# Expert down weights gathered as f32 and cast on the way, instead of cast ahead

### What is the reference?

```python
h = h + merged @ w_mix_out[l]                      # mixing
h = h + memory_cross_attention(rms_norm(h, ...), ...)
h = h + hierarchical_moe(rms_norm(h, ...), ...)

def expert_block(args):
    xb, e = args
    gu = xb @ w_gu[e]                              # w_gu[e]: 2048 x 1024
    g, u = gu[:, :D_EXPERT], gu[:, D_EXPERT:]
    return (jax.nn.silu(g) * u) @ w_dn[e]          # w_dn[e]: 512 x 2048
```

### Which lines change?

The bf16 copy of the down weights is dropped. The experts' stage gathers the down weights from the f32 input, and the transfer casts them to bf16 as it writes the slot. The casts ahead are the 128 of the gate and up weights; they are issued by the end of the gated merge (21 in the attention core instead of 32, 45 in the merge), and none in the mixing stage. The separate semaphore and bounds for the last two experts go.

```diff
-    def precast(self, n, after=None, val=0):
+    def precast(self, n):
 
         pool, I = self.pool, self.I
-        if val > 0 and self.n_precast < 6 * NPRE:
-            pool.wait_ge(after, val)
         for _ in range(n):
-            if self.n_precast >= 6 * NPRE:
+            if self.n_precast >= 4 * NE:
                 return
-            ex, m = divmod(self.n_precast, 6)
+            ex, m = divmod(self.n_precast, 4)
             self.n_precast += 1
...
+            r0 = ex * 128 + 32 * m
+            pool.dma_start(out=self.wguB[r0:r0 + 32, :].rearrange("a (b c) -> (a b) c", c=2048),
+                           in_=I['w_gu'][r0:r0 + 32, :].rearrange("a (b c) -> (a b) c", c=2048)).then_inc(self.s_wB[ex // 8], 16)
...
                                        op=ALU.mult).then_inc(diag_d, 1)
-                self.precast(2)
+                self.precast(2 if j % 3 == 1 else 1)
...
             for j in range(KC):
-                if j < KC - 1:
-                    self.precast(3)
+                self.precast(3)
...
             for pi in range(NP):
-                if pi < NP - 1:
-                    for u in range(6):
-                        self.precast(1, pe_mix, 8 * pi + u + 3)
-                else:
-                    self.precast(6 * NPRE, pe_mix, 4 * NT)
                 if pi > 1:
                     pool_scatter(pi - 2)
...
         def load_dn(i):
+
             s = i % NSL
-            rows, last = ((NE - NLATE) * 128, w_early) if i < NE - NLATE else (NE * 128, w_last)
-            pool.indirect_dma_start(out=wdn[:, s * LDN:(s + 1) * LDN], out_offset=None, in_=self.wdnB[0:rows, :],
+            pool.indirect_dma_start(out=wdn[:, s * LDN:(s + 1) * LDN], out_offset=None, in_=I['w_dn'][:, :],
                                     in_offset=bass.IndirectOffsetOnAxis(ap=widx[:, i:i + 1], axis=0),
-                                    bounds_check=last, oob_is_err=False).then_inc(wdn_loaded[s], 16)
+                                    bounds_check=w_last, oob_is_err=False).then_inc(wdn_loaded[s], 16)
```

More of the change, by code:

```diff
@@ L41 @@
 NP = NT // 2
-NLATE = 2
 NEGM = -30000.0
-NPRE = NE
 RING = 5
@@ L123, in build @@
         self.wguB = self.dscratch("wguB", [NE * 128, KC * 2 * DE], BF16)
-        self.wdnB = self.dscratch("wdnB", [NE * 128, FC * D], BF16)
         self.hnS = self.dscratch("hnS", [T, D], BF16)
@@ L130, in build @@
         self.s_stage = self.sem('stage')
-        self.s_wB = self.sems('wB', 5)
+        self.s_wB = self.sems('wB', 4)
         self.s_tab_init = self.sem('tab_init')
@@ L226, in ring_wait @@
         return self.wr[i % RING]
-    def precast(self, n, after=None, val=0):
+    def precast(self, n):
         pool, I = self.pool, self.I
-        if val > 0 and self.n_precast < 6 * NPRE:
-            pool.wait_ge(after, val)
         for _ in range(n):
-            if self.n_precast >= 6 * NPRE:
+            if self.n_precast >= 4 * NE:
                 return
-            ex, m = divmod(self.n_precast, 6)
+            ex, m = divmod(self.n_precast, 4)
             self.n_precast += 1
[L238 to L241, removed]
-            else:
-                r0, dst, src = ex * 128 + 64 * (m - 4), self.wdnB, I['w_dn']
-                pool.dma_start(out=dst[r0:r0 + 64, :].rearrange("a (b c) -> (a b) c", c=2048),
-                               in_=src[r0:r0 + 64, :].rearrange("a (b c) -> (a b) c", c=2048)).then_inc(self.s_wB[ex // 8 if ex < NE - NLATE else 4], 16)
+            r0 = ex * 128 + 32 * m
+            pool.dma_start(out=self.wguB[r0:r0 + 32, :].rearrange("a (b c) -> (a b) c", c=2048),
+                           in_=I['w_gu'][r0:r0 + 32, :].rearrange("a (b c) -> (a b) c", c=2048)).then_inc(self.s_wB[ex // 8], 16)
     def stage_a(self, es):
@@ L470, in pool_prog @@
             for c in range(8):
-                self.precast(5, taps, 4 * c)
+                if c > 0:
+                    pool.wait_ge(taps, 4 * c)
+                self.precast(5)
                 self.ring_to(2 * c + RING + 2)
@@ L1755, in map_dve @@
             assert step(cp(out=toki[:], in_=w0[:])) == S_TOK
-        w_early, w_last, t_last, y_last = pool.to_reg((NE - NLATE) * 128 - 1), pool.to_reg(NE * 128 - 1), pool.to_reg(T - 1), pool.to_reg(2 * T - 1)
+        w_last, t_last, y_last = pool.to_reg(NE * 128 - 1), pool.to_reg(T - 1), pool.to_reg(2 * T - 1)
         def load_gu(i):
             s = i % NSL
-            rows, last = ((NE - NLATE) * 128, w_early) if i < NE - NLATE else (NE * 128, w_last)
-            pool.indirect_dma_start(out=wgu[:, s * LGU:(s + 1) * LGU], out_offset=None, in_=self.wguB[0:rows, :],
+            pool.indirect_dma_start(out=wgu[:, s * LGU:(s + 1) * LGU], out_offset=None, in_=self.wguB[:, :],
                                     in_offset=bass.IndirectOffsetOnAxis(ap=widx[:, i:i + 1], axis=0),
-                                    bounds_check=last, oob_is_err=False).then_inc(wgu_loaded[s], 16)
+                                    bounds_check=w_last, oob_is_err=False).then_inc(wgu_loaded[s], 16)
         def load_dn(i):
             s = i % NSL
-            rows, last = ((NE - NLATE) * 128, w_early) if i < NE - NLATE else (NE * 128, w_last)
-            pool.indirect_dma_start(out=wdn[:, s * LDN:(s + 1) * LDN], out_offset=None, in_=self.wdnB[0:rows, :],
+            pool.indirect_dma_start(out=wdn[:, s * LDN:(s + 1) * LDN], out_offset=None, in_=I['w_dn'][:, :],
                                     in_offset=bass.IndirectOffsetOnAxis(ap=widx[:, i:i + 1], axis=0),
-                                    bounds_check=last, oob_is_err=False).then_inc(wdn_loaded[s], 16)
+                                    bounds_check=w_last, oob_is_err=False).then_inc(wdn_loaded[s], 16)
         def load_x(i):
@@ L1786, in pool_prog @@
             for k in range(4):
-                pool.wait_ge(self.s_wB[k], 768 if k < 3 else 96 * (8 - NLATE))
+                pool.wait_ge(self.s_wB[k], 16 * 4 * NE // 4)
             pool.dma_start(out=wgu[:, 0:LGU], in_=self.wguB[0:128, :]).then_inc(wgu_loaded[0], 16)
-            pool.dma_start(out=wdn[:, 0:LDN], in_=self.wdnB[0:128, :]).then_inc(wdn_loaded[0], 16)
+            pool.dma_start(out=wdn[:, 0:LDN], in_=I['w_dn'][0:128, :]).then_inc(wdn_loaded[0], 16)
             pool.memset(tokT[:], BIG).then_inc(prep, 1)
@@ L1809, in pool_prog @@
             for k in range(NPOS):
-                if k + 2 == NE - NLATE:
-                    pool.wait_ge(self.s_wB[4], 96 * NLATE)
                 if 3 <= k + 2 < NPOS:
```

### Where does the old version spend its time?

The page is one execution under the profiler, slowest core; times in us unless marked ns, Lnnn a source line. Parts: engine busy times, 40 slices in busy tenths (PEclk is TensorE's granted clock), DMA queues, the critical chain, the costliest instruction groups (busy, mean ns, idle before and its releaser), DMA issues.

```text
span 3834.3 us, 43098 instructions; the slowest of 8 cores (3778.3 to 3834.3 us)
## 1 busy us (share of the span) xinstructions
PE 2849.1 (74%) x14854; PEld 1408.9 (37%) x14854; DVE 1126.1 (29%) x1553; ACT 856.5 (22%) x1673; POOL 591.8 (15%) x701
## 2 busy tenths in 40 slices
PE   3899994985568999999567476666149998989820
PEld 2344441532223444444323243334124444444410
DVE  5211114235541111111123233335123333333334
ACT  5000015455540111111132122223001111111100
POOL 0000000012221212112000000000022332222210
PEclk9999997986669999999788788877569999999965
DMA  8899999669999999996999999978877878988878
GB/s 224 100 113 107 115 112 103 105 88 107 112 111 134 127 123 134 126 123 97 203 135 155 113 109 122 136 113 103 84 273 244 291 248 288 331 322 299 276 241 304
DMA packets 97720, 637.62 MB, mean 166 GB/s; under 512 B 27479, under 2 KB 43991, under 8 KB 71264
## 3 DMA queue, kind: packets, MB, share of 16 engines
q0 software_dynamic: 63984, 522.34, 75.9%
q1 hardware_dynamic: 33536, 112.54, 12.8%
HBM read 1024.30 MB, written 284.97 MB: 341 GB/s over the span
## 4 chain that ended last, share of the span: by engine, by line
PE 52%; DMA 23%; ACT 7%; DVE 7%; another core or an unknown queue 6%; issue 5%; DVEq 0%; POOL 0%; SPq 0%; ACTq 0%; POOLq 0%
DMA s_wgu<-wguB,s_widx 10%; PE p_psC L497 6%; PE p_psG L938 6%; PE p_psG L933 5%; PE p_psGt L1848 4%; PE p_psUp L1848 4%; DMA y<-s_htH 3%; PE p_psQ L674 3%; ACT s_P L827 3%; PE p_psYa L946 3%; PE p_psYc L943 3%; PE p_psA L483 3%; PE p_psB L488 3%; PE p_psY L1863 2%
## 5 line engine op out<-in xcount | busy, mean ns | idle before, releaser
L1156 PE MATMUL p_PM<-s_wmix,s_mgt 128*128 128x512 bf16 x1024 | 260.3, 413 | 210.0 <-DMA s_mgt<-mergedS 89.5
L1848 PE MATMUL p_psGt<-s_wgu,s_XeT 128*128 x1008 | 257.6, 414 | 80.3 <-DMA s_wgu<-wguB,s_widx 73.6
L938 PE MATMUL p_psG<-s_xnT,s_wr 128*128 128x512 bf16 x1024 | 233.5, 381 | 10.6 <-DMA s_wr<-w_ring 10.6
L933 PE MATMUL p_psG<-s_xnT,s_wr 128*128 128x512 bf16 x1024 | 233.2, 381 | 1.6 <-DVEq L93 1.6
L1156 PEld LDWEIGHTS p_PM<-s_wmix,s_mgt 128*128 128x128 bf16 x1024 | 104.8, 105 | 343.7 <-issue 253.4
L1863 PE MATMUL p_psY<-s_wdn,s_actT 128*128 x1008 | 227.9, 379 | 1.1 <-ACT s_actT L1910 1.1
L1848 PE MATMUL p_psUp<-s_wgu,s_XeT 128*128 x1008 | 227.8, 379 | 0.0
L497 PE MATMUL p_psC<-s_u,s_diag 128*128 128x512 bf16 x992 | 215.8, 378 | 14.8 <-DVE s_u L527 14.8
L964 DVE TENSOR_TENSOR s_s<-p_psYc,s_s 128x512 f32<-128x512 f32 x64 | 44.3, 691 | 524.1 <-PE p_psYc L943 524.1
L1931 DVE TENSOR_TENSOR s_hact<-p_psUp,s_sg 128x512 bf16<-128x512 f32 x63 | 43.6, 692 | 521.9 <-PE p_psUp L1848 521.9
L1848 PEld LDWEIGHTS p_psGt<-s_wgu,s_XeT 128*128 128x128 bf16 x1008 | 104.2, 105 | 209.6 <-issue 123.9
(11 more groups left out here) (294 smaller groups left out, 4137.8 us busy)
## 6 DMA issues: line engine op xcount, KB each, us to landing
wguB<-w_gu POOLq DMA_DIRECT2D x128, 1024.0 KB, 25.8
wdnB<-w_dn POOLq DMA_DIRECT2D x64, 1024.0 KB, 23.5
s_wr<-w_ring POOLq DMA_DIRECT2D x82, 512.0 KB, 14.8
s_xtA<-x SPq DMA_DIRECT2D x16, 1024.0 KB, 8.3
s_htH<-h2S SPq DMA_DIRECT2D x16, 1024.0 KB, 6.6
y<-s_htH SPq DMA_DIRECT2D x16, 1024.0 KB, 9.5
s_hxD<-x SPq DMA_DIRECT2D x9, 1024.0 KB, 47.6
h2S<-s_hxD SPq DMA_DIRECT2D x9, 1024.0 KB, 61.8
```

The costliest lines, as they stand in the source:

```text
L933: m = pe.matmul(psG0[nb][:], wg0[:, kc, :], xnT[:, kc, ns], start=(kc == 0), stop=(kc == KC - 1))
L938: m = pe.matmul(psG1[nb][:], wg1[:, kc, :], xnT[:, kc, ns], start=(kc == 0), stop=(kc == KC - 1))
L1156: m = pe.matmul(PM[n % 2][:], mgt[t % 2][:, kc, :], wmix[cg][:, kc, :], start=(kc == 0), stop=(kc == KC - 1))
L1848: m = pe.matmul(ps[:], XeT[i % 2][:, kc, :], wgu8[:, bass.ds(off + 2 * (kc * 2 * DE + o), 2 * DE)].bitcast(BF16), start=(kc == 0), stop=(k ...
```

### How fast was the old version?

| | us |
|---|---|
| time before, median of 3 (3827.83 to 3837.43) | 3830.91 |
| the profiled execution, its own time | 3835.34 |
| its span, slowest core (core 0) | 3834.3 |
| spans of the other cores | 3778.3 to 3807.5 |
| PE busy | 2849.1 (74%) |
| DVE busy | 1126.1 (29%) |
| ACT busy | 856.5 (22%) |
| POOL busy | 591.8 (15%) |
| software DMA queue, share of 16 engines | 75.9% |
| hardware DMA queue, share of 16 engines | 12.8% |

### Did it help?

Run time went down by 2.8%.

The kernel after took 3735.5 us as the median of its executions, against 3848.91 us for the kernel before on the same chip. Both sets hold executions in which the cores of one die ran at a lower granted clock; without those the kernel after has a median of 3727.58 us and the ratio is 0.9716, with a 95% interval from 0.9675 to 0.9757. The kernel became about 2.8% faster.

The account below looks back on a forecast made before the run. The prediction took transfers to bound the mixing stage and TensorE the experts' stage, which would turn DMA-bound. From 3831 us it took 285 (240 waits, 45 clock) and 5, added 195, and got about 3736 us, range 3645 to 3845.

Parts of the forecast that it names:

- The mixing stage is bound by transfers, and its waits go: Mixing stage: transfers bound it; without the 53 casts, TensorE waits of 260 us come back nearly whole, at 240 us.
- A higher clock gives 45 us: Mixing stage: TensorE no longer pauses as long, so a higher granted clock gains 45 us.
- The gain up to the experts' stage, 285 us and 5 us: Before the experts' stage: 285 us from mixing waits and clock, perhaps 5 us more in the attention core.
- shorter queues in the attention core: Attention core: shorter queues give perhaps 5 us more.
- The experts' stage loses 195 us: Experts' stage: casting down weights takes 285 us more queue work; the stage turns DMA-bound, about 995 us, 195 us longer.
- the assumed 96%: Experts' stage: software queue 96% busy with about 955 us of work, so the stretch lasts about 995 us.
- The strongest way to the other side: Experts' stage: gathers issued too late keep the queue at 84%, 340 us longer, about 3880 us; slower had chance 0.16.

### Why was the prediction right in its total, and where two of its terms were off?

The forecast was 3736 us; the median measured was 3735.5 us. That closeness is luck: both the gain and the loss were put too high, the gain of 290 us by 34 us and the loss of 195 us by 47 us (from slowest core to slowest core), and these misses nearly cancel. Single executions differ by far more than half a microsecond (3707.4, 3719.7 and 3735.8 us are three of them), and the ratio, 0.9716, says that the kernel gained some 2.8% where 2.5% was forecast.

The main cause of the outcome: the kernel before had more transfer work in its mixing stage than fits beside the compute engines' own work there, because 53 casts of expert weights from HBM to HBM ran beside the loads and stores of the stage on the same DMA engines. With the casts gone the stage takes 664.2 us instead of 870.7, as the mean of the cores. Putting 42 of the casts back into the kernel after brought the stage to 852.6 us. The gather that casts costs 131.2 us in the experts' stage: that is what was saved when the kernel after gathered bf16 rows of the same size in place of the down weights (rows of another matrix, so its results are others), and with the casting gather alone put into the kernel before, 134.6 us were added. The loss is smaller than the gain, so the kernel ends earlier.

**The mixing stage is bound by transfers, and its waits go: right.** Before, TensorE waited there on core 0 89.5 us for merged tiles, 67.7 and 37.9 us for additions behind loads of x, and 65.0 us before the router's products, nearly all of it behind the last burst of casts. The forecast gave back 240 us. On core 0, from the first mixing product to the moment at which the experts' first load is issued, TensorE's idle time fell from 381 us (915.2 less 534.7 busy) to 130 us (649.8 less 520.1), by 251 us. The Trainium skill states in "DMA: Bandwidth & Descriptors", section "Issuing engines are not separate DMA queues", that transfers started by different engines run on the same 16 DMA engines and interleave. By that rule transfers that SyncE issues would suffer under casts that GpSimd issues, and the traces agree: a store of h from SyncE's queue landed after 3.9 us without casts and after 61.8 us with them.

**How large a part the casts have: not asked, and it mattered.** The forecast treated the 53 casts as one lump. Their price is no sum of equal parts. With 27 of them put back, three for each pair of tiles, the stage took 670.7 us, only 6.5 us more than with none. With 42, six for each pair, it took 852.6 us, 188.4 us more. In a stretch that the compute engines' own work fills for 440 us, about six pairs, the transfers took 372 us with three casts a pair and 542 us with six.

**A higher clock gives 45 us: mis-sized.** The granted clock did rise, from 0.76 to 0.86 on core 0, but the same 2960 matmuls took 534.7 us before and 520.1 after, 15 us less. A mean clock counts idle stretches too (in a pause of 38 us it was 0.53); what it costs has to be read from the products. In the trace of before a group of 16 output-mixing products behind a pause of 37.85 us took 6.29 us, and the next such group took 3.62 us:

```profile
2420.15 6.29 PE L1156 MATMUL p_PM<-s_wmix,s_mgt 128*128 128x512 bf16 x16 [37.85 <-DVE s_hx L1397]
2426.28 3.62 PE L1239 MATMUL p_PX<-s_wxo,s_oxT 128*128 128x512 bf16 x16
2429.74 0.61 PE L1227 MATMUL p_PB<-s_pxT,s_vx 128*128 128x128 bf16 x8
2430.18 3.62 PE L1156 MATMUL p_PM<-s_wmix,s_mgt 128*128 128x512 bf16 x16
```

The granted clock was 0.50 (1.2 GHz) in the first 2.9 us of the first group and 1.00 (2.4 GHz) in the last one. So this pause cost about 2.7 us of slow products. At that price, the 11 waits behind merged tiles, loads of x and the casts come to 30 us at most (an estimate). The Trainium skill says in "TensorE: Matmul & The Clock Gate", section "What's actually happening", that the slow state is the default and activity releases it; that is the order seen here, slow products first and full speed after them.

**The gain up to the experts' stage, 285 us and 5 us: too large.** Measured from slowest core to slowest core it was 255.6 us, and as the mean of the cores 219.6 us, of which 13.1 us lie ahead of the mixing stage and 206.5 us in it. The forecast gave 5 us to the former, for shorter queues in the attention core. The attention core didn't end earlier (its last scores product starts at 1121 us in both, as the mean of the cores); the gated merge behind it did, by 13 us. Before, every core waited once, early in the merge, 8.9 to 12.8 us for a weight load, after none did, which fits a shorter queue, but no run tried that alone. Apart from the clock, the gain was too large because it was read from one core. Core 0, the slowest, spent 915.2 us in the stage, the others 842.6 to 899.3: the wait behind the last burst of casts, 65.0 us on core 0, was 37.3 us as the mean of the cores. After, core 0 needed 649.9 us and the slowest to the end was another one. The waits of the slowest core overstated what the others, and so the kernel, could gain.

**The experts' stage loses 195 us: mis-sized, the mechanism right.** It was to turn from bound by TensorE to bound by DMA. The software queue's share is 92%, against 80% where the same kernel gathered bf16. TensorE's wait for down weights rose from nothing to 56.8 us, and that for gate and up weights from 73.6 to 117.2 us. But 147.6 us were lost between the slowest cores, 127.6 us as the mean. The cast into SBUF had been put at 7.2 us per MB written, an estimate set below the 8.1 us of a stretch where such loads were mixed with HBM-to-HBM casts; no row of before showed it alone. It was about 6.1, against 2.92 for a plain gather: the queue had some 195 us more to do (826 us for 216.15 MB with the cast, where 2.92 us per MB make 631), not 285. With 195 for 285 and the measured 92% for the assumed 96%, the forecast's own sum gives (671 + 195) / 0.92 = 941 us for its stretch of 800, so 141 us longer, between the two measured values. On TensorE the price shows, core 2 with the cast against core 2 without it, as 88 us more of waiting for gathers and some 42 us of slower products behind those waits, at a granted clock of 0.91 instead of 0.96.

**The strongest way to the other side did not come.** It said that the gathers might be issued too late to keep the queue fuller than the 84% of before, which would have meant 3880 us. The share rose to 0.92, with each gather issued at the same step as before. That a queue that lags more often has its next gather waiting is the likely reason; it wasn't tested.

### What carries over to other kernels?

Background transfers cost this kernel next to nothing while their time and that of the stage's loads and stores fitted beside the engines' work (27 casts, 6.5 us), and much once it didn't (42 casts, 188.4 us). So compare the two sums per round of the stage, with the prices that transfers have under such a load, and spread the transfers until they fit, before moving them out altogether. A cast that is moved from an early copy into the load where the data is used isn't saved but paid at another place; here the queue had some 195 us more to do there, the stage grew by 131.2 us, and it paid off because more was won elsewhere. Read waits from a middle core as well as from the slowest, and price a low clock by the durations of the products behind a pause, not by its mean.

### What did the runs show of the hardware that was not expected?

- A gather of f32 rows from HBM that writes bf16 into SBUF took about 6.1 us per MB written (an estimate: the cast added 195 us to the queue's work, over about 62 MB of down weights), a plain bf16 gather in the same stage 2.92 us. Per MB read the casting gather, with 3.05 us, is thus about as fast as the plain one: here it cost what its f32 bytes cost.
- Casts made the other queue's transfers dearer before they delayed the stage: with about the same 37 MB, the hardware queue's packets took 178 us without casts, 237 us with three casts a pair and 215 us with six. At three the stage was only 6.5 us longer.
- Stores of h landed after 3.8 us with the engines at 41% and after 46.9 us at 91%, while the rate was only 121 GB/s: with casts from HBM to HBM in the queues the engines were nearly full at less than half of the 274 GB/s that gathers reached at 80%. The rate leaves out what a cast reads: the same down weights count about the same MB whether the gather reads them as f32 or as bf16 (216.15 and 218.67 MB).
- With six casts a pair the stage was 12.6 us longer than the range expected from transfer times, and a pair took slightly longer than in the kernel before (99.4 against 96.0 us). Why the pace in the saturated state differs by that much was not tried.
